# Hybrid layer on eight cores: indexer keys projected in a pass of their own, norms applied to the scores

**Profiler page.** How to read it: one execution, slowest core, us unless ns; L and a number is a source line. 1 busy time by engine, 2 the same in 40 slices (tenths; PEclk the granted TensorE clock), 3 DMA queues, 4 the chain that set the end, 5 groups by cost and what they waited for, 6 DMA issues and landing times.

```text
span 240.6 us, 3768 instructions; the slowest of 8 cores (234.5 to 240.6 us)
## 1 busy us (share of the span) xinstructions
PE 225.4 (94%) x1325; PEld 199.4 (83%) x1325; DVE 181.9 (76%) x331; ACT 123.2 (51%) x233; POOL 174.5 (73%) x161
## 2 busy tenths in 40 slices
PE   7699999999999999999899999953999999999994
PEld 6488888999689899999789989943788888999773
DVE  0499996249999999999999999999459895551122
ACT  2665583054566776536583749960525464522210
POOL 1589559879986996999997877899999998000020
PEclk9889999999999999999999999996559999999999
DMA  5999823853543354232334532661783996011002
GB/s 110 278 319 236 263 76 77 143 153 90 131 114 94 104 147 103 80 96 78 103 105 157 143 98 68 109 216 31 233 204 107 256 264 221 0 33 57 0 0 87
DMA packets 16899, 31.18 MB, mean 130 GB/s; under 512 B 2401, under 2 KB 9074, under 8 KB 16626
## 3 DMA queue, kind: packets, MB, share of 16 engines
q1 hardware_dynamic: 16882, 30.96, 46.8%
HBM read 30.43 MB, written 0.52 MB: 129 GB/s over the span
## 4 chain that ended last, share of the span: by engine, by line
DVE 48%; PE 43%; issue 4%; DMA 2%; ACT 1%; SPq 0%; DVEq 0%; ACTq 0%
DVE relus L1068 17%; PE ps L382 9%; PE ps L383 8%; PE ps L384 8%; PE ps L675 5%; PE ps L654 4%; DVE a_tok L1075 3%; DVE cand L1088 3%; DVE ksq L1029 3%; DVE scores L1058 2%; DVE xu_lo L1141 2%; PE ps L718 2%; PE ps L644 2%; PE ps L677 2%; DMA x_raw<-in_xT 2%
## 5 line engine op out<-in xcount | busy, mean ns | idle before, releaser
L1252 POOL TENSOR_TENSOR own_lo<-raw,own_hi 128x384 fp32r<-128x384 f32 (+2 forms) x40 | 52.8, 1335 | 11.7 <-ACT own_hi L795 11.3
L1068 DVE TENSOR_SCALAR_CACHE_REDUCE relus<-scores,cand 128x1024 uint8<-128x1024 f32 x32 | 40.6, 1269 | 0.0
L795 ACT ACTIVATE own_hi<-raw 128x384 fp32r<-128x384 f32 (+2 forms) x40 | 22.9, 579 | 14.0 <-PE ps L384 8.0
L675 PE MATMUL ps<-kd,xu_hi 128*128 128x384 f32 x56 | 21.2, 429 | 6.5 <-DVE xu_lo L1141 6.3
L382 PE MATMUL ps<-wa_hi,hT_hi 128*128 128x468 f32 x64 | 24.7, 385 | 1.9 <-DVE hT_lo L1012 1.9
L383 PE MATMUL ps<-wa_lo,hT_hi 128*128 128x468 f32 x64 | 24.8, 387 | 0.0
L384 PE MATMUL ps<-wa_hi,hT_lo 128*128 128x468 f32 x64 | 24.6, 384 | 0.0
L1141 DVE SCALAR_TENSOR_TENSOR xu_lo<-xu_raw,rstd,xu_hi 128x512 fp32r<-128x512 f32 x14 | 18.9, 1357 | 5.7 <-ACT xu_hi L846 5.7
L1012 DVE SCALAR_TENSOR_TENSOR hT_lo<-x_raw,norm_g,hT_hi 128x512 fp32r<-128x512 f32 x16 | 15.0, 936 | 8.3 <-ACT hT_hi L764 8.3
L1361 POOL TENSOR_TENSOR wo_lo<-wo_raw,wo_hi 128x1024 fp32r<-128x1024 f32 x8 | 20.4, 2545 | 0.7
L382 PE MATMUL ps<-wg_hi,hT_hi 128*128 128x288 f32 x64 | 19.3, 301 | 0.3 <-PE ps L384 0.2
(11 more groups left out here) (240 smaller groups left out, 675.1 us busy)
## 6 DMA issues: line engine op xcount, KB each, us to landing
x_raw<-in_xT SPq DMA_DIRECT2D x16, 256.0 KB, 5.5
raw<-in_w_own SPq DMA_DIRECT2D x16, 256.0 KB, 2.7
wo_raw<-in_w_out SPq DMA_DIRECT2D x8, 512.0 KB, 5.4
xu_raw<-in_x SPq DMA_DIRECT2D x14, 256.0 KB, 5.6
raw<-in_w_a SPq DMA_DIRECT2D x8, 234.0 KB, 4.8
raw<-in_w_own SPq DMA_DIRECT2D x8, 224.0 KB, 2.7
raw<-in_w_own SPq DMA_DIRECT2D x8, 192.0 KB, 2.5
raw<-in_w_gv SPq DMA_DIRECT2D x8, 192.0 KB, 2.5
```

The source lines that it names most:

```text
L675: mm(bank[c][:, 0:2 * GKW], xu_hi[:, i % 2, tiles(c)], flat(kd[:, t, :, :]), start=first, stop=final, skip_group_check=True)
L795: run(own_hi[m % RING][:, 0:own_width(m)], raw[:, i % RAW, 0:own_width(m)], ACT.Copy).then_inc(own_rounded, 1)
L1068: link(vec.tensor_scalar(out=seen[:, 0:S], in0=scores[:, :], scalar1=threshold, scalar2=None, op0=op, op1=ALU.add, accum_out=cnt[:, :]))
L1252: gp.tensor_tensor(own_lo[m % RING][:, 0:width], raw[:, (NSHARED + m) % RAW, 0:width], own_hi[m % RING][:, 0:width].bitcast(F32), ALU.subt ...
```

**Timings so far.**

| what | before |
|---|---|
| time, median of 3 runs (243.12 to 246.48) | 246.27 us |
| profiled execution: its own time | 242.32 us |
| its span, slowest core (cores 234.5 to 240.6) | 240.6 us |
| TensorE matmul busy | 225.4 us, 94% |
| VectorE busy | 181.9 us, 76% |
| GpSimd busy | 174.5 us, 73% |
| ScalarE busy | 123.2 us, 51% |
| chain that ended last, shares | VectorE 48%, TensorE 43% |
| counting pass of the search, VectorE L1068, x32 | 40.6 us, 1269 ns each |
| HBM traffic | 31.18 MB, mean 130 GB/s |

**Computes.**

```python
h = rms_norm(x, norm_g)
proj = h @ w_in
(aq, ak, av, az, iq, ik, iw, pu, pz, gq, gk, gv, gg, gz) = split_columns(proj)
q = rms_norm(aq.reshape(B, S, 6, 64), att_q_gain) * 64 ** -0.5
k = rms_norm(ak.reshape(B, S, 6, 64), att_k_gain)
iw = iw * 4 ** -0.5
# sparse_attention: iq has 4 heads of 64, ik one shared key of 64
s = relu(einsum('bqhd,bsd->bqhs', iq, ik))
score = einsum('bqhs,bqh->bqs', s, iw)      # then causal, -inf elsewhere
_, idx = lax.top_k(score, 256)              # softmax attention over these keys
# gated linear attention: gg (16 columns) makes the forget gates
glog = log_sigmoid(gg @ gla_w_gate + gla_b_gate) / 16
# each mixer times silu of its gate columns, concatenated, @ w_out, + x
```

**Modification.** The 468 columns of the first pass are divided. Indexer key and gate rank (80 columns of weights, now the stationary side) are projected over all 1,024 tokens straight into transposed form, two banks of PSUM; the indexer weights join the indexer queries (260 columns), which are projected inside the pass. Of the attention keys (384 columns) three token tiles are made in the pass, and five after the dots. Indexer keys, queries and weights are not normalised on leaving PSUM: the scores are multiplied by the token's norm, spread over the partitions by eight transposes, and the indexer weights by the query's norm, squared. The gate columns are multiplied by the same spread norms. GpSimd adds the squares of the second half of the tokens, and VectorE those of the first half; VectorE makes the rests of the query weights in four pieces in the pass. ScalarE squares the keys. The sums and normalisations of the keys move to other steps of the search. The mask outside the causal part is -1e30 in place of -3e38. Loads are reordered, the input ahead of the key weights. The core of the diff:

```diff
+EARLY = 3
+KEY_BANK = (3, 4, 5, 2, 3, 4, 5, 6)
+NORMS_IN = {1: (0, 1), 2: (2, 3), 3: (4, 5), 5: (6, 7)}
+SUM_AT = (1, 2, 3, 4, 5, 7, 9, 11)
+NORM_AT = (14, 15, 16, 17, 19, 20, 23, 24)
+QSS_AT = 25
...
+            def index_keys(k, half):
+                pe.wait_ge(wig_ready, k + 1)
+                pe.wait_ge(hT_ready, 2 * k + half + 1)
+                cols = slice(512 * half, 512 * half + 512)
+                last = three(bank[half][0:IGW, :], wig_hi[:, k, :], wig_lo[:, k, :], hT_hi[:, k, cols], hT_lo[:, k, cols],
+                             k == 0, k == K - 1)
+                if k == K - 1:
+                    last.then_inc(ikgT_made, 1)
+            def index_queries(k):
+                pe.wait_ge(wiq_split, k // 2 + 1)
+                last = three(bank[2][:, 0:IQW], hT_hi[:, k, tiles(OWN)], hT_lo[:, k, tiles(OWN)], wiq_hi[:, k, :], wiq_lo[:, k, :],
+                             k == 0, k == K - 1)
+                if k == K - 1:
+                    last.then_inc(iq_made, 1)
+            def key_tile(t, k):
+                last = three(bank[KEY_BANK[t]][:, 0:AW], hT_hi[:, k, tiles(t)], hT_lo[:, k, tiles(t)], wk_hi[:, k, :], wk_lo[:, k, :],
+                             k == 0, k == K - 1)
+                if k == K - 1:
+                    last.then_inc(k_made, 1)
             for k in range(K):
+                index_keys(k, 0)
+                if k == K - 1:
+                    index_queries(k - 1)
+                    pe.wait_ge(hT_ready, 2 * K)
+                    index_queries(k)
+                index_keys(k, 1)
+                if k % 2 == 0 and k >= 2:
+                    index_queries(k - 2)
+                    index_queries(k - 1)
                 pe.wait_ge(w_ready, k + 1)
-                for t in range(T):
-                    if t % 4 == 0:
-                        pe.wait_ge(hT_ready, 2 * k + t // 4 + 1)
-                    last = three(bank[t][:, 0:WA], hT_hi[:, k, tiles(t)], hT_lo[:, k, tiles(t)], wa_hi[:, k, :], wa_lo[:, k, :],
-                                 k == 0, k == K - 1)
-                    if k == K - 1:
-                        last.then_inc(a_made, 1)
+                for t in range(EARLY):
+                    key_tile(t, k)
                     if k == K - 1 and t == 0:
-                        pe.wait_ge(sq_added, 2 * K)
-                        for u in range(T):
-                            last = mm(bank[0][:, SSC + u:SSC + u + 1], sq_sum[:, tiles(u)], ones[:, :], start=False, stop=(u == T - 1),
-                                      skip_group_check=True)
-                        last.then_inc(ss_made, 1)
-            pe.wait_ge(a_kept, 1)
-            pe.wait_ge(wiq_split, 1)
-            for k in range(K):
-                last = three(bank[0][:, 0:IH * IDIM], hT_hi[:, k, tiles(OWN)], hT_lo[:, k, tiles(OWN)], wiq_hi[:, k, :], wiq_lo[:, k, :],
-                             k == 0, k == K - 1)
-            last.then_inc(iq_made, 1)
-            pe.wait_ge(const_in, SMALL)
-            for t in range(T):
-                pe.wait_ge(a_kept, max(t + 1, 4))
-                last = nc.tensor.transpose(bank[2 + t // 4][0:IGW, tiles(t % 4)], a_tok[:, t, 0:IGW], ident)
-                if t % 4 == 3:
-                    last.then_inc(ikgT_made, 1)
-            pe.wait_ge(iq_kept, 1)
-            pe.wait_ge(a_kept, T)
-            for h in range(IH):
-                last = nc.tensor.transpose(bank[4][0:IDIM, tiles(h)], iq_tok[:, h * IDIM:(h + 1) * IDIM], ident)
-            last.then_inc(iqT_made, 1)
+                        pe.wait_ge(iq_kept, 1)
+                        pe.wait_ge(ident_in, 16)
+                        for h in range(IH):
+                            last = nc.tensor.transpose(bank[2][0:IDIM, tiles(h)], iq_tok[:, h * IDIM:(h + 1) * IDIM], ident)
+                        last.then_inc(iqT_made, 1)
+            for half in range(2):
+                pe.wait_ge(sq_added[half], K)
+            for u in range(T):
+                last = mm(bank[5][:, SSC + u:SSC + u + 1], sq_sum[:, tiles(u)], ones[:, :], start=False, stop=(u == T - 1),
+                          skip_group_check=True)
+            last.then_inc(ss_made, 1)
...
-                    last = three(bank[(6, 4)[h % 2] + half], iq_hi[0:IDIM, h, :], iq_lo[0:IDIM, h, :], ik_hi[0:IDIM, cols],
+                    last = three(bank[(6, 0)[h % 2] + half], iq_hi[0:IDIM, h, :], iq_lo[0:IDIM, h, :], ik_hi[0:IDIM, cols],
                                  ik_lo[0:IDIM, cols], True, True)
                 last.then_inc(dots_made, 1)
-            shared_tile(0, 0, K - 2)
-            dots(0)
-            dots(1)
-            shared_tile(0, K - 2, K)
-            dots(2)
-            pe.wait_ge(gg_kept, 2)
+            def spread_norms():
+                pe.wait_ge(rstd_ready, 1)
+                pe.wait_ge(dots_relu, IH - 1)
+                for t in range(T):
+                    last = nc.tensor.transpose(bank[6 + t // 4][:, tiles(t % 4)], rstd[:, t:t + 1].broadcast_to([P, P]), ident)
+                last.then_inc(norms_made, 1)
+            for h in range(IH):
+                dots(h)
+            spread_norms()
+            for t in range(EARLY, T):
+                if t == T - 1:
+                    pe.wait_ge(gg_scaled, 1)
+                elif t > EARLY:
+                    pe.wait_ge(k_kept, t - EARLY)
+                for k in range(K):
+                    key_tile(t, k)
+            pe.wait_ge(dots_relu, IH)
+            shared_tile(0)
...
-            act.wait_ge(iq_in, 16)
-            act.wait_ge(hT_ready, 2 * K)
-            act.wait_ge(sq_added, 2 * K)
-            run(flat(wiq_hi[:, :, :]), flat(w_iq[:, :, :]), ACT.Copy).then_inc(wiq_rounded, 1)
-            act.wait_ge(rstd_ready, 1)
-            for t in range(T):
-                act.wait_ge(a_made, t + 1)
-                run(a_tok[:, t, :], bank[t][:, 0:WA], ACT.Copy, scale=rstd[:, t:t + 1]).then_inc(a_kept, 1)
+                if i % 4 == 1:
+                    j = i // 4
+                    pair = slice(2 * j, 2 * j + 2)
+                    act.wait_ge(iq_in[j], 16)
+                    run(flat(wiq_hi[:, pair, :]), flat(w_iq[:, pair, :]), ACT.Copy).then_inc(wiq_rounded, 1)
             r_own = rstd[:, OWN:OWN + 1]
             act.wait_ge(iq_made, 1)
-            run(iq_tok[:, :], bank[0][:, 0:IH * IDIM], ACT.Copy, scale=r_own).then_inc(iq_kept, 1)
+            run(iq_tok[:, :], bank[2][:, 0:IQW], ACT.Copy).then_inc(iq_kept, 1)
             for half in range(2):
                 act.wait_ge(ikgT_made, half + 1)
-                run(ik_hi[0:IDIM, 512 * half:512 * half + 512], bank[2 + half][0:IDIM, :], ACT.Copy).then_inc(ik_rounded, 1)
+                act.wait_ge(x_squared, 2 * K)
+                run(ik_hi[0:IDIM, 512 * half:512 * half + 512], bank[half][0:IDIM, :], ACT.Copy).then_inc(ik_rounded, 1)
             act.wait_ge(iqT_made, 1)
-            run(flat(iq_hi[0:IDIM, :, :]), bank[4][0:IDIM, :], ACT.Copy).then_inc(iq_rounded, 1)
+            act.wait_ge(sq_added[0], K)
+            run(flat(iq_hi[0:IDIM, :, :]), bank[2][0:IDIM, :], ACT.Copy).then_inc(iq_rounded, 1)
+            act.wait_ge(ones_ready, 1)
+            run(ikgT[GP:IGW, :], flat(ps[GP:IGW, 0:2, :]), ACT.Copy).then_inc(gg_kept, 1)
...
+            act.wait_ge(rstd_ready, 1)
+            for t in range(T):
+                act.wait_ge(k_made, t + 1)
+                if t == T - 1:
+                    round_own(0)
+                r, src = rstd[:, t:t + 1], bank[KEY_BANK[t]][:, 0:AW]
+                run(k_tok[:, t, :], src, ACT.Copy, scale=r)
+                if t >= 2:
+                    act.wait_ge(k_added, t - 1)
+                run(ksq[:, t % 2, :], src, ACT.Square, scale=r).then_inc(k_kept, 1)
+            for m in range(1, RING):
+                round_own(m)
...
-                dve.wait_ge(x_squared, i + 1)
-                if k == 0:
-                    dve.sem_inc(sq_added, 1)
-                else:
-                    dve.wait_ge(sq_added, i - 1)
-                    vec.tensor_tensor(sq_sum[:, cols], sq_sum[:, cols], x_sq[:, i % 2, :], ALU.add).then_inc(sq_added, 1)
-            dve.wait_ge(wiq_rounded, 1)
-            vec.tensor_tensor(flat(wiq_lo[:, :, :]), flat(w_iq[:, :, :]), flat(wiq_hi[:, :, :]).bitcast(F32), ALU.subtract).then_inc(wiq_split, 1)
-            dve.wait_ge(ss_made, 1)
-            vec.tensor_scalar(rtmp[:, :], bank[0][:, SSC:SSC + T], 1.0 / D, EPS, ALU.mult, ALU.add).then_inc(ms_ready, 1)
-            def sum_keys(t):
-                dve.wait_ge(a_kept, t + 1)
-                k = a_tok[:, t, IGW + IH:WA]
-                link(vec.tensor_tensor(ksq[:, t % 2, :], k, k, ALU.mult))
-                own.step(vec.tensor_reduce(kss[:, t, :], ksq[:, t % 2, :].rearrange("p (h n) -> p h n", h=HEADS), axis=AX.X, op=ALU.add))
-            for t in range(T // 2):
-                sum_keys(t)
-            dve.wait_ge(const_in, SMALL)
-            dve.wait_ge(iq_made, 1)
```

(120 more changed lines are left out.)

68 lines of the change are left out of this document (31 added, 37 removed).

**Estimate beforehand.** TensorE was taken to bound the kernel, VectorE a near second. 246.3 + 3.8 added work + 3 first-pass waits + 3 idle behind the dots - 4 back = 252 us, range 240 to 260.

**Outcome.** Change in run time: +5.9%.

| | before | after |
|---|---|---|
| time, median of 4 runs | 244.99 us (243.12 to 246.48) | 258.81 us (258.44 to 259.39) |
| ratio | 1 | 1.0587, 95% interval 1.0458 to 1.0717 |
| profiled execution: own time, span | 242.32, 240.6 us | 258.44, 256.7 us |
| mean granted clock, by core | 0.936 to 0.978 | 0.933 to 0.978 |

The account below looks back on a forecast made before the run.

Parts of the forecast that it names:

- GpSimd needs 3.9 us for a slice: First pass: splits of 464 columns plus 512 squares take GpSimd 3.9 us per slice, against 3.3 us of TensorE work.
- the term for TensorE's waits in the first pass: First pass: TensorE waits some 3 us in all because GpSimd needs longer per slice over eight slices.
- The added TensorE work, 3.8 us: Index pass and key tiles: by estimated column counts, TensorE gets 3.8 us more work; transposes removed and added cancel.
- The idle time between the dots and the next key tile: Between the dots and key tile 3: late norms and their transposes leave TensorE about 3 us idle.
- The low clock that the prediction expected again: After the idle behind the dots: low clock returns, as at 58 to 85 us before (0.66 and 0.70).
- The 4 us that were to come back: Earlier first matmul, the old wait for query rests and smaller waits after the search: about 4 us back.
- The search began 9 us earlier and not 15: VectorE's threshold search: expected to start some 15 us earlier, though most of that only waits for TensorE.

**Why the prediction was right or wrong.**

The prediction was 252 us, in a range of 240 to 260, for a measured 258.8 us beside 245.0. The direction was right and the range held the time, but the loss was given as 6 us and is 13.8 us. The step that failed is the term for TensorE's waits in the first pass: it was put at some 3 us, and measured 11.6 us of waits, with a low clock behind them.

The main cause is the pace of the first pass. The prediction took it that GpSimd needs 3.9 us for a slice against 3.3 us of TensorE work. (0.6 us for each of eight slices is 4.8 us, so that even its own figures make more than 3.) From first to last, the input rests came 5.3 us apart for each slice (5.8 to 45.5 us over 7.5 slices; before, 7.5 to 37.1 us, 4.0). TensorE waited 11.6 us (10.5 for input rests, 1.1 for weight rests and query weight rests) and its clock in the pass was 0.88, so it did 26.5 us of work in the time in which it had done 40 us before. The pass ended at 52 us, before at 51, and five key tiles, 20.8 us of TensorE, then stood behind it. What shows it: with all squares put back on VectorE the pass ended 7.4 us earlier and the kernel took 250.3 us, 8.5 us less, and with seven additions on GpSimd left out it took 248.9 us. With all squares on VectorE and two more key tiles taken out of the pass, the pass ended only 1.2 us earlier and the kernel took 256.5 us in place of 250.3.

Two things were missed in that term. ScalarE squares and rounds in one queue and had two slots for squares, so that GpSimd's additions, which come behind two weight splits in its order, held up the input itself; the prediction let them delay only the weights and the norms. With eight slots in place of two the kernel took 253.1 us, so the hand-over is some 5 us of the 8.5. And GpSimd's own work was 4.6 us a slice and not 3.9: an addition took 1.71 us for 1.6, and the split of 464 columns 2.87 us for 2.26, since its part of 80 columns alone takes 1.0 us in two instructions.

A third part of the waits has nothing to do with GpSimd's additions. TensorE waited 4.9 us for input rests before the first addition started at 19.07 us, in place of 1.6 us before the change. ScalarE stood there waiting for transfers, 2.66 us of it for the first piece of the query weights, which the change puts ahead of the second slice's inputs (2.6 to 3.4 us on the eight cores). With the seven additions left out this part stayed (5.1 us, all before 18 us), and no other wait for input rests was left. No run took the early part away, so what it costs is not shown.

The added TensorE work, 3.8 us, came from the column count, and the matmul pitch bears it out (0.23 us for 512 columns, 0.17 to 0.175 for 384). No run took it away alone. Without any squares behind the first slice the kernel is 1.3% (-0.1 to 2.7) slower than the kernel before, which leaves room for it and does not show it.

The idle time between the dots and the next key tile, with a low clock after it, did not come. TensorE waited 0.3 us there instead of 3, and 60 to 85 us ran at full clock. The norms were indeed late (the power starts at 54.2 us, before at 47.6), but the dots too started only at 53.8 us, and took 5.8 us while the norms were made. The low clock that the prediction expected again had been read on one core; on the other slowest core of the kernel before the same stretch was at full clock already. After the change the low clock lay in the first pass, at 85 to 100 us (0.77) and at 150 to 170 us (0.84), each with a wait of TensorE in it, and over the whole span its mean was 0.951, between the 0.936 and 0.957 of the two cores before.

The 4 us that were to come back came, and more. The first matmul starts at 6.7 us in place of 8.4, and the end behind the own chunks is 5 us shorter than on one slowest core of before and 12 us shorter than on the other, where TensorE had waited 6.12 us for VectorE. The search began 9 us earlier and not 15. Against it stand 5.5 us of waits for the own weight rests (0.8 and 0.2 on the two cores before). The squares on GpSimd do not explain these: 2.0 us stand at 87 us, where GpSimd itself waited 2.9 us for ScalarE's rounding, and 3.5 us at 150 us, behind GpSimd's work on the forget gates and the query norms. Three of the faster cores of the kernel before had a wait of 2.6 to 3.5 us for the same rests.

GpSimd's load can also cost time behind the pass. With the squares of the second half on GpSimd as the only change to the kernel before it took 249.9 us, 5.8 more, though TensorE never waited within the pass: the norms came 7 us later, and TensorE waited 2.5 us behind the pass and 4.2 us for the first own weight rests.

The last part is not settled. With the squares on VectorE 5.8 us of loss (2.4%, 1.5 to 3.3) are left, for which there are 5.8 us of idle TensorE in the pass (2.7 us before 18 us and 3.1 us behind it, where VectorE was busy without a gap), 3.8 us of added columns and a wait of 3.6 us for own weights, less what the end gives back. How it divides between them was not measured.

**What to carry to other kernels.**

Before work is taken out of a pass, read what paces that pass, from the distance between its input preparations and not only from the busy share of TensorE: here TensorE at 100% had 5.0 us of work a slice where the inputs came every 4.0 us, with VectorE busy 10.00 and 9.25 of 10 us from 20 to 40 us, so a pass with 3.3 us of matmuls a slice could not get shorter by the difference unless the inputs came faster too, and what was moved out became work behind it. Give additions to an idle engine only after adding up what that engine does per slice, in order, and after looking at whose buffer it holds; a producer with two slots passes the delay on to all that stands behind it in its own queue. When a load is moved ahead, look also at what stands behind its first use: here ScalarE waited 2.66 us for the first piece of the query weights, with the rounding of the next inputs behind it in its queue. (Whether those inputs had landed by then the trace does not show.)

**What the runs showed of the hardware.**

In these traces VectorE and GpSimd slow each other down where both work on float32 tensors in SBUF at the same time. In the kernel with all squares on VectorE the same addition took 0.68 us at 41 us and 1.50 us at 37 us, the same rest 0.74 and 1.50 us; in the changed kernel GpSimd's rest of 384 columns took 1.00 us at 9.56 us, with VectorE idle, and up to 1.33 us beside it. From VectorE's timeline with all squares on VectorE (start, length, instruction):

```profile
29.75 1.50 DVE L1077 SCALAR_TENSOR_TENSOR hT_lo<-x_raw,norm_g,hT_hi 128x512 fp32r<-128x512 f32 x1
...
37.27 1.50 DVE L1084 TENSOR_TENSOR sq_sum<-sq_sum,x_sq 128x512 f32<-128x512 f32 x1
38.69 0.74 DVE L1077 SCALAR_TENSOR_TENSOR hT_lo<-x_raw,norm_g,hT_hi 128x512 fp32r<-128x512 f32 x1
...
41.23 0.68 DVE L1084 TENSOR_TENSOR sq_sum<-sq_sum,x_sq 128x512 f32<-128x512 f32 x1
```

GpSimd's timeline of the same kernel shows it at work beside the long ones, and idle for 3.9 us beside the short ones:

```profile
29.38 1.33 POOL L1313 TENSOR_TENSOR wk_lo<-raw,wk_hi 128x384 fp32r<-128x384 f32 x1
...
36.90 1.32 POOL L1313 TENSOR_TENSOR wk_lo<-raw,wk_hi 128x384 fp32r<-128x384 f32 x1
42.11 0.95 POOL L1346 MEMSET ikgT<- 32x1024 f32 x1 [3.90 <-DVE sq_sum L1084]
```

The Trainium skill, "GPSIMD Engine Reference", section 1, Specifications, states that GpSimd's SBUF interfaces are shared with VectorE, with contention when a VectorE instruction has two SBUF inputs. Both instructions above have two, and the trace agrees: beside GpSimd the addition took 2.2 times as long and the rest 2.0 times. So an addition given to GpSimd is not off VectorE's hands for nothing: VectorE's rest of 512 columns took 1.13 us in the mean after the change and 0.94 us before.

The low clock moves between stretches from core to core. In one execution of the kernel before, 58 to 85 us ran at 0.68 on core 5 and at 1.00 on core 2, and 160 to 180 us at 0.69 and 0.59; both cores had a span of 240.6 us. A gain that is read off the clock of one stretch on one core can be gone on the next.
